# Sums of squares of q and k from a high and a low part, in two single-pass products

## The diff under test

The square, still made by ScalarE in float32, is copied by ScalarE into a high part (fp32r); GpSimd subtracts this from the square to get a low part. TensorE multiplies both by ones in fp32r and adds them in the same bank. The parts lie in memory of `X0`, free at that time, with two places of each kind: heads 0 and 2 share one, heads 1 and 3 the other. The ones are copied once to fp32r.

```diff
+        ones_r = sb("ones_r", [P, P], F32R)
...
+        def square_part(h, i):
+
+            return X0[:, 2 * i + h % 2, :, :].rearrange("p a t -> p (a t)")
...
 GpSimd, in each layer, between the clearing of DT and the wait for the gates:
+                for h in range(DN_HEADS):
+                    pool.wait_ge(*sq_hi.at(layer, h + 1))
+                    nc.gpsimd.tensor_tensor(square_part(h, 1), sq[:, h % 3, :], square_part(h, 0).bitcast(F32),
+                                            ALU.subtract).then_inc(sq_lo.sem, 1)
...
 TensorE:
                 def sum_squares(h):
-                    pe.wait_ge(*squared.at(layer, h + 1))
+                    pe.wait_ge(*sq_lo.at(layer, h + 1))
                     pe.wait_ge(*convd.at(layer, 4 + h))
-                    nc.tensor.matmul(bank[3 + h][:, :], ones, sq[:, h % 3, :], start=True,
-                                     stop=True).then_inc(sumsq.sem, 1)
+                    for i in range(2):
+                        m = nc.tensor.matmul(bank[3 + h][:, :], ones_r[:, :], square_part(h, i), start=i == 0, stop=i == 1)
+                    m.then_inc(sumsq.sem, 1)
...
 ScalarE, at the end of square(h):
                     nc.scalar.activation(sq[:, h % 3, :], QK[:, h, :, :].rearrange("p a t -> p (a t)"),
                                          ACT.Square).then_inc(squared.sem, 1)
+                    act.wait_ge(*squared.at(layer, h + 1))
+                    if h >= 2:
+                        act.wait_ge(*sumsq.at(layer, h - 1))
+                    nc.scalar.activation(square_part(h, 0), sq[:, h % 3, :], ACT.Copy).then_inc(sq_hi.sem, 1)
```

More of the change, by code:

```diff
@@ L371, in build @@
         squared = signal("squared", 4)
+        sq_hi = signal("sq_hi", 4)
+        sq_lo = signal("sq_lo", 4)
         sumsq = signal("sumsq", 4)
@@ L557, in _ @@
             pool.wait_ge(ident_made.sem, 2)
+            made(nc.gpsimd.tensor_copy(ones_r[:, :], ones))
             made(nc.gpsimd.affine_select(out=ident.unsqueeze(1), in_=ident.unsqueeze(1), compare_op=ALU.not_equal, fill=one,
@@ L817, in enter_ffn @@
                 if layer == 0 and f == 0:
-                    pe.wait_ge(ident_made.sem, 3)
+                    pe.wait_ge(ident_made.sem, 4)
                     for _ in range(WARM):
@@ L2337, in _ @@
             dve.wait_ge(zeroed.sem, 1)
-            dve.wait_ge(ident_made.sem, 3)
+            dve.wait_ge(ident_made.sem, 4)
             def mixer_casts(layer):
```

## What the kernel has to compute

```python
def l2_normalize(t):
    tf = t.astype(jnp.float32)
    return tf * lax.rsqrt(jnp.sum(tf * tf, axis=-1, keepdims=True) + EPS)

    qkv = jax.nn.silu(causal_depthwise_conv(jnp.concatenate([q, k, v], axis=-1), conv_w))
    q, k, v = jnp.split(qkv, 3, axis=-1)
    q = l2_normalize(q.reshape(B, S, DN_HEADS, DN_HEAD_DIM)) * (DN_HEAD_DIM ** -0.5)
    k = l2_normalize(k.reshape(B, S, DN_HEADS, DN_HEAD_DIM))
```

## Where the time went without the edit

| what | value |
|---|---|
| time, median of 3 runs | 1041.63 us (1041.61 to 1042.81) |
| the profiled execution | 1040.92 us, its span 1039.1 us |
| TensorE (PE) busy | 1024.7 us, 99% |
| weight loads (PEld) | 886.3 us, 85% |
| VectorE (DVE) | 741.5 us, 71% |
| ScalarE (ACT) | 606.9 us, 58% |
| GpSimd (POOL) | 212.3 us, 20% |
| TensorE on the chain that ended last | 94% |

### Its profile

One profiled execution on the slowest core, in us unless ns is written; L12 is line 12 of the kernel. 1 busy time (PEld: TensorE's weight loads), 2 busy tenths in 40 slices (PEclk: granted clock), 3 DMA queues, 4 the chain that ended last, 5 costly groups with the idle time before them and its releaser, 6 DMA issues.

```text
span 1039.1 us, 18922 instructions
## 1 busy us (share of the span) xinstructions
PE 1024.7 (99%) x6464; PEld 886.3 (85%) x6464; DVE 741.5 (71%) x1201; ACT 606.9 (58%) x1070; POOL 212.3 (20%) x253
## 2 busy tenths in 40 slices
PE   7999999999999999999999999999999999999997
PEld 6888888899987888888888888889989888888885
DVE  5777666799776766666686666668986876666665
ACT  6555555787555655555675555558774556555554
POOL 3755111100400221111122111110014003111111
PEclk9999999999999999999999999999999999999999
DMA  8866666585124576666647666665731238666661
GB/s 260 263 190 188 188 185 191 143 240 154 62 62 122 163 211 192 183 188 195 183 133 217 194 183 183 193 172 161 223 102 63 82 101 245 200 183 188 192 185 41
DMA packets 249882, 176.79 MB, mean 170 GB/s; under 512 B 5876, under 2 KB 235401, under 8 KB 249705
## 3 DMA queue, kind: packets, MB, share of 16 engines
q1 hardware_dynamic: 248800, 174.35, 56.7%
q0 software_dynamic: 400, 1.43, 0.4%
q10 hardware_dynamic: 632, 0.34, 0.1%
HBM read 175.05 MB, written 1.05 MB: 169 GB/s over the span
## 4 chain that ended last, share of the span: by engine, by line
PE 94%; DVE 2%; ACT 1%; POOL 1%; issue 1%; DVEq 0%; POOLq 0%; ACTq 0%
PE bank L737 29%; PE bank L740 15%; PE bank L721 13%; PE bank L722 13%; PE bank L723 13%; PE bank L746 1%; PE bank L781 1%; PE bank L1109 1%; PE bank L1122 1%; DVE xr L2044 1%; PE bank L1042 1%; PE bank L995 1%; DVE Wl L1828 0%; PE bank L788 0%; PE bank L1024 0%
## 5 line engine op out<-in xcount | busy, mean ns | idle before, releaser
L1828 DVE TENSOR_TENSOR Wl<-raw,Wh 128x1024 fp32r<-128x1024 f32 x324 | 417.9, 1298 | 78.7 <-ACT Wh L1374 78.6
L1374 ACT ACTIVATE Wh<-raw 128x1024 fp32r<-128x1024 f32 x324 | 331.7, 1054 | 82.8 <-PE bank L723 82.2
L737 PE MATMUL bank<-X,Wh 128*128 128x512 f32 x1344 | 336.8, 393 | 0.0
L737 PEld LDWEIGHTS bank<-X,Wh 128*128 128x128 f32 x1344 | 246.7, 188 | 49.0
L740 PEld LDWEIGHTS bank<-X,Wl 128*128 128x128 f32 x1344 | 182.8, 189 | 14.7 <-DVE Wl L1828 0.9
L616 POOL TENSOR_TENSOR gact<-gact,pooled 128x256 f32<-128x256 f32 x88 | 77.6, 882 | 569.5 <-DVE gact L1922 432.4
L740 PE MATMUL bank<-X,Wl 128*128 128x256 f32 x1344 | 187.4, 282 | 0.0
L721 PE MATMUL bank<-Wh,aH 128*128 128x512 f32 x336 | 132.8, 395 | 1.4 <-DVE aL L1943 1.3
L722 PE MATMUL bank<-Wl,aH 128*128 128x512 f32 x336 | 131.8, 392 | 0.0
L723 PE MATMUL bank<-Wh,aL 128*128 128x512 f32 x336 | 131.5, 392 | 0.0
L1480 ACT ACTIVATE dec<-bank 128x256 f32<-128x256 f32 x88 | 33.6, 382 | 125.0 <-PE bank L740 124.9
(11 more groups left out here) (308 smaller groups left out, 1290.2 us busy)
## 6 DMA issues: line engine op xcount, KB each, us to landing
raw<-in_ffn_w_gate SPq DMA_DIRECT2D x88, 512.0 KB, 4.0
raw<-in_ffn_w_up SPq DMA_DIRECT2D x88, 512.0 KB, 3.7
raw<-in_ffn_w_down SPq DMA_DIRECT2D x88, 512.0 KB, 4.4
raw<-in_w_in SPq DMA_DIRECT2D x48, 512.0 KB, 4.6
raw<-in_w_out SPq DMA_DIRECT2D x16, 512.0 KB, 3.3
cst<-in_consts POOLq DMA_DIRECT2D x1, 1200.0 KB, 8.4
xr<-in_x SPq DMA_DIRECT2D x2, 512.0 KB, 4.3
out_x<-big SPq DMA_DIRECT2D x3, 256.0 KB, 2.1
```

What stands on the lines that cost most here:

```text
L737: nc.tensor.matmul(b[:, :], piece(Wh, s)[:, k, :], X[:, k, :, :], start=k == 0, stop=False)
L1374: return nc.scalar.activation(Wh[:, s, 0:D_MODEL], raw[:, s, :], ACT.Copy).then_inc(hi_cast.sem, 1)
L1828: return nc.vector.tensor_tensor(Wl[:, s, 0:D_MODEL], raw[:, s, :], Wh[:, s, 0:D_MODEL].bitcast(F32), ALU.subtract).then_inc(lo_cast.sem, 1)
```

## Timing with the edit

Change in run time: +1.5%.

The change takes 1057.78 us (median of 4 runs, 1057.53 to 1059.58) against 1042.13 us of the kernel before on the same chip: a ratio of 1.015, 95% interval 1.0138 to 1.0161. It is 15.65 us slower; 1052.0 us was forecast, with a range of 1047.5 to 1056.5.

What follows compares the result with a forecast made beforehand. TensorE was taken to bound the kernel, but the late ScalarE and VectorE chain then leads: 2 x 5.3 = 10.6 us more, net of the saving, gives 1052.0 us, range 1047.5 to 1056.5.

Steps and rivals of the forecast that it cites:

- ScalarE stands some 7.4 us for TensorE's first sum of squares: At head 2's new copy, ScalarE, there at 239.9 us, waits some 7.4 us, until about 247.3.
- TensorE's third v piece 2.1 us late: It waits for the eighth piece's convolution, now ending at about 251.5 us; before, the piece started at 249.4.
- The chain of the gates and norms 6.4 us late, less 1.04 us of slack: ScalarE's and VectorE's gates, norms and decay, 6.4 us late with 1.04 slack before the Gram matrices, lead some 5.3 late.
- the 8.0 us forecast for the stand and the copy: Head 2's stand (some 7.4 us) and copy (0.6) move the eighth piece's convolution end from 243.5 to about 251.5 us.
- 5.3 each were forecast: In each of two layers' mixers, the late gates chain holds up TensorE's triangular inverse, some 5.3 us net of the saving.
- GpSimd's subtraction of 1.2 us: Making a square's low part takes about 1.2 us, estimated between 0.88 for 256 elements and twice that.
- The last sum of squares, forecast 4.0 us late: TensorE's last sum in the mixer starts at about 256.4 us instead of 252.4.
- The shorter products save up to 3.4 us: Sums of squares: 0.86 us a head becomes about 0.45; eight heads save some 3.4 us. Alone: 1038.3 us.

## Review

### Why the prediction was wrong

The direction and the place were right, the size was not. The forecast was 10.4 us more than the kernel before; 15.65 us more were measured, outside the range.

**The main cause.** The new copy of head 2's square waits, in ScalarE's own list, for TensorE's first sum of squares, because its part shares memory with head 0's. ScalarE stood 7.59 us at it in the first layer, and all its later work, with VectorE's behind it, moved. With a third place of each kind, so that head 2's copy waited for nothing, and every added operation kept, the kernel took 1041.27 us instead of 1057.78. With only ScalarE's waits for TensorE's sums put behind the squares of heads 2 and 3 of the kernel before, that took 1055.37 us instead of 1042.59. So the wait is needed for the loss and makes 12.8 of the 15.65 us by itself (12.0 of 14.6 by TensorE's products in the two mixers).

**ScalarE stands some 7.4 us for TensorE's first sum of squares: right.** 7.59 us were measured.

**TensorE's third v piece 2.1 us late: too little.** It came 3.2 us late (253.65 instead of 249.02 us, less the 1.4 us by which this execution was late from its start). For the most part that is the time at which the piece started before, read too late by 0.4 us, the end of the stand, 0.3 us later than put, and VectorE's cast, 1.45 instead of 1.23 us.

**The chain of the gates and norms 6.4 us late, less 1.04 us of slack: this is the step that failed.** Behind the convolution of the eighth piece the forecast followed ScalarE's list alone. That had idle time in the kernel before, which took up a part of the 8.0 us forecast for the stand and the copy, and so leads to 6.4. ScalarE itself did come to its table load behind the last copy 6.8 us late (256.83 instead of 248.61 us, less 1.4), near the forecast. But there it stood another 0.68 and 1.32 us for VectorE, and its last step of the gates came 8.6 us late (260.43 instead of 250.45, less 1.4).

VectorE needs ScalarE's high part for its next cast, and it had hardly any idle time there: it was busy 9.70 of the 10 us up to 240. Its cast moved from 240.87 to 250.62 us, 8.35 us net of the late start. From there its list (casts, convolutions, the gates' small steps) ran without a pause: 9.61 us to the step behind the gates' exponential, against 9.38 before, of which 0.89 were a wait. So the chain was 8.6 us late (the decays began at 271.40 instead of 261.42 us, less 1.4), not 6.4. The slack before VectorE's Gram step was priced rightly: 1.1 us were taken up, and the step came 7.45 us late. By TensorE's products the first mixer cost 7.35 us and the second 7.3, where 5.3 each were forecast; 14.6 of the 15.65 us are these two.

The Trainium skill, "PSUM — Partial Sum Buffer", section "Engine vs sequencer instructions", calls the queues of ScalarE, VectorE and GpSimd strict FIFO. The trace agrees: VectorE stood 7.76 us at a cast, until 250.62 us, with a small step of the gates behind it whose input ScalarE had written by 220.15 us and which ran at 257.11.

**GpSimd's subtraction of 1.2 us: nearly right in itself (1.27 to 1.44 us), but its effect on VectorE was left out.** One small VectorE step took 1.24 instead of 0.16 us and one cast 1.45 instead of 1.23, side by side with it. That is 1.3 us in the first layer that the kernel with only the waits added did not have, and the matched products have the same 1.3 us a layer between the two kernels (14.6 against 12.0 us in two mixers). No run took away the meeting of the two engines alone.

**Nothing was said of the clock, and nothing was lost by that.** The granted clock fell to 0.50 (1.2 GHz) for the third v piece, after pauses of 1.7 and 1.9 us, and its products started over 5.05 us instead of 3.13. The last sum of squares, forecast 4.0 us late, started 5.25 us late (258.91 instead of 252.26, less 1.4), 0.6 us after GpSimd's part for it was ready (258.33). With products put into those pauses the clock stayed at 2.4 GHz and the kernel took 1057.65 us, the same as 1057.78. TensorE was not what the mixer's end waited for.

**The shorter products save up to 3.4 us: not shown in the time.** Without head 2's wait the kernel can't be told from the one before (ratio 0.9999, interval 0.9979 to 1.002). Its trace has TensorE 1.6 us to the good behind the sums of squares of the first layer and gives 0.64 back in the triangular inverse. There it waits 0.6 us for ScalarE, whose and VectorE's chain is not early with it (the cast behind the gates at 253.71 instead of 252.95 us, 0.28 late net of this execution's late start of 0.48); that the added copy and subtraction do this is likely and was not tested. Whether the 0.95 us a layer that are left are a real gain can't be told from these runs.

### What to carry to other kernels

Before a wait goes into an engine's list, look what else stands behind it there, and which engines take their work from that: follow the delay into the fullest of them, not only down the list that has the wait. Two places in place of three cost more here (16.5 us) than the products that they were for could save (3.4 us). An engine that runs at half clock behind a pause is not a cost as long as another chain ends later; a run with the clock held up tells which.

### What the runs showed of the hardware that was not expected

- Two pauses of TensorE, of 1.7 and 1.9 us with a sum of 0.7 us between, were followed by a granted clock of 0.50; filled with products, the clock stayed at 1.00. In the kernel before with only the waits added, one pause of 2.21 us was followed by half clock in the first layer and not in the second (0.61 and 1.00 in the windows behind it).
- A VectorE step on 8 columns took 1.24 us instead of 0.16, and ended with GpSimd's subtraction on 512 columns (258.35 and 258.33 us); with no subtraction beside it the step took 0.16 us.
- The clock of the first 20 us varies from run to run (1.00, 0.91 and 0.83 in three traces), and the kernel before has times of 1041.34 to 1044.11 us on one chip. Differences of 1 us are not to be read from one trace.
